# Weight products 512 columns wide in the token-major phases, and an output projection that begins inside the delta rule's last rounds

## The chip, the cores and the metric

The kernel runs on one core of one Trainium2 chip. The metric is device time in microseconds (us) of one execution of the whole program; lower is better. A TensorE clock of 1.00 in a profile means 2.4 GHz, 0.50 means 1.2 GHz.

The engines are named as the profile names them: PE (TensorE matmuls) with PEld (its loads of the stationary operand), DVE (VectorE), ACT (ScalarE), POOL (GpSimd) and SP (SyncE, which here only issues DMAs).

## The reference

256 tokens of width 1024 go through two mixers with residuals, and then through a second block.

```python
# first block, i = 0: gated DeltaNet; i = 1: short convolution
x = x + rms_norm(mixer_i(rms_norm(x, pre_norm_w[i])), post_norm_w[i])

# gated DeltaNet
qkv, z, b_logit, a_logit = split(h @ w_in)
q, k, v = split(silu(causal_depthwise_conv(qkv, conv_w)))   # 8 q/k heads, 16 v heads, all 128 wide
o = chunked_gated_delta_rule(l2_normalize(q), l2_normalize(k), v, g, beta)
y = (rms_norm(o, norm_w) * silu(z)) @ w_out                 # 2048 -> 1024

# short convolution
u, b_gate, c_gate, z = split(h @ w_in, 4)                   # 1024 -> 4 x 2048
y = (b_gate * causal_depthwise_conv(c_gate * u, conv_w) * silu(z)) @ w_out

# second block
shift, scale, gate = split(c @ w_ada + b_ada)
h = rmsnorm(x, pre_norm_g) * (1 + scale) + shift
q, k, v, z_ret, u_val, u_gate, z_conv, g_a, g_b = split(h @ w_in)
y_a = (head_groupnorm(retention(rotary(q), rotary(k), v)) * silu(z_ret)) @ w_ret_out
y_b = (silu(layernorm(conv31(u_val * sigmoid(u_gate)))) * silu(z_conv)) @ w_conv_out
x = x + gate * rmsnorm((sigmoid(g_a) * y_a + sigmoid(g_b) * y_b) @ w_out, post_norm_g)
```

All is float32, and all weights are read from HBM once.

## The kernel before

Five engine programs are written out by hand in the order in which each engine runs them. They meet only in semaphores. No scheduler orders anything.

**Weight products.** Weights come in 132 chunks of 1 MB, each 8 blocks of 128 rows by 256 columns (`[128, 8, 256]`), issued by SP (line 319) into a ring of four buffers `w_raw`. Each chunk is worked on in two halves of four row blocks. For each half ACT rounds the weights to fp32r (`w_hi`, line 848, one 128x1024 instruction), DVE subtracts (`w_lo = w_raw - w_hi`, line 1261, one 128x1024 instruction), and PE multiplies. The activations are split in the same way, so that a product is three fp32r matmuls, hi by hi, hi by lo and lo by hi (`product`, lines 458 to 462). There are four buffers each of `w_hi` and `w_lo`. A half of a chunk is 24 matmuls of 128x256. Semaphores: `lo_ready` says that a half is split, `half_done` that PE has used it (which frees the two split buffers, and a raw buffer after two halves), `bank_free` that an accumulator was read.

**Phases.** The chunks go through 14 phases in this order, with so many chunks: qkv 16, z 8, gdn_out 8, sc_in 32, sc_out 8, glu 8, qk 8, v 8, zret 8, zconv 4, gates 8, ret_out 8, conv_out 4, w_out 4. In the channel-major phases the weights are the stationary operand and the 256 tokens stream. In the token-major phases (z, gdn_out, sc_out, v, zret, w_out; 44 chunks, 2112 matmuls) the activations are stationary (128 tokens at a time) and 256 columns of weights stream. An accumulator bank holds both token halves of a 256-column block, `[2, 256]`. In the deep phases (gdn_out, sc_out: 2048 input channels) two chunks make one block. ACT reads the finished banks of z, v and zret (silu or copy to `zo` and others, line 996 for z). In gdn_out, sc_out and w_out DVE multiplies a finished bank by the norm's weight (`y_block`, line 1326) and ACT takes its squares (`y_squares`, line 901).

**Rounds.** Between z and gdn_out PE runs the delta rule in 18 rounds. The 16 heads go in four groups `p` of four (here called pairs, after NPAIR). Group `p` enters its stages in round 4, 6, 8 or 10 and runs one stage a round: state times operands, a right hand side `R` (DVE, line 1521), state updates, values `V` (ACT, line 1048), outputs, and then DVE's gated RMS norm (lines 1507, 1534, 1538, 1542), whose result `zo` is turned by PE to channel-major (`turn_y`, line 732) and split by ACT and DVE to `yT_hi` and `yT_lo` (lines 1062 and 1548). `turn_y(p)` stands in rounds 11, 13 and 15 for groups 0 to 2. Behind the rounds come gdn_out's chunk 0 (which needs groups 0 and 1 alone), `turn_y(3)`, and gdn_out's other seven chunks. The stages of a group depend on each other through PE, ACT and DVE, so that these engines wait for one another in the rounds. Raw buffer 2 lies on the memory of a state of the delta rule, so that SP loads into it (gdn_out's chunk 2) only when the last `V` is written (`vn_ready`).

**Second block.** The 31 taps of the convolution of `a` are spread over DVE's program beside the weight splits of v and zret (line 1666, 9 or 8 taps a chunk in v and 7 in zret). In zret each head's retention output and group norm run on PE, DVE and ACT too. ACT and DVE run in the order of their programs, so a split that stands behind such an operation waits for it. Beside sc_out's end stand 48 matmuls of one column for shift, scale and gate (line 762).

## Time and profile before

| | |
|---|---|
| time, three runs | 938.87, 941.65, 946.87 us; median 941.65 |
| the profiled execution | 945.75 us, of which the span is 943.8 |
| its mean granted TensorE clock | 0.968 |
| busy: PE, PEld, DVE, ACT, POOL | 95%, 94%, 73%, 54%, 5% |
| z, 8 chunks | 138.5 to 197.9 us of the span |
| the rounds | 197.9 to 254.4 |
| gdn_out, 8 chunks, with `turn_y(3)` | 254.4 to 302.2 |
| sc_out, 8 chunks | 499.6 to 545.9 |
| v and zret, 16 chunks | 654.2 to 762.4 |
| w_out, 4 chunks | 912.6 to 936.2 |

A row of the profile's groups reads: line, engine, operation, output <- inputs by the program's names (buffer numbers left out), shape, count; behind the bar the busy time in us, the mean ns of one, and the idle time of the engine just before these instructions with what ended it. For matmuls the name behind the arrow that comes first is the streaming operand and the second the stationary one. A matmul's own duration includes its way through the array, so what a stream of them costs is read from the distance of their starts, not from the duration.

### The profile page before, as it was taken

What the parts mean: (1) busy time and instruction counts of PE and PEld (TensorE: products, weight loads), DVE (VectorE), ACT (ScalarE), POOL (GpSimd) and SP (SyncE); (2) the same over time, 40 slices, a digit from 0 to 9 for tenths busy, and PEclk for the clock granted to TensorE, in tenths of its full rate; (3) what the DMA queues carried; (4) which work ended last, traced back from release to release, by engine and by line L of the source; (5) the groups of instructions that cost most, each with busy time, mean ns of one, the idle gap of its engine ahead of it and who ended that gap; (6) DMA issues with size and microseconds to landing.
All of it is one profiled execution on the core that took longest, in us unless ns stands there. A gap on an engine that the chain in (4) does not pass through costs nothing.

```text
span 943.8 us, 18534 instructions
## 1 busy us (share of the span) xinstructions
PE 898.8 (95%) x7490; PEld 884.4 (94%) x7490; DVE 691.7 (73%) x1096; ACT 511.4 (54%) x749; POOL 46.0 (5%) x48
## 2 busy tenths in 40 slices
PE   5889998999898899999999989999999989999996
PEld 5889998989897899999999989999999889999996
DVE  4676887935755667777767567899998789956873
ACT  4596875736453555556546555333346566435642
POOL 0001120112010000000000000000001120001000
PEclk9999998979999799999999979999999999999998
DMA  7834564520377257777779516555554445555431
GB/s 215 256 94 153 169 193 143 177 32 3 127 228 225 81 197 251 254 250 257 252 246 289 186 48 205 173 182 186 168 174 139 134 135 178 180 181 177 151 118 45
DMA packets 162010, 161.69 MB, mean 171 GB/s; under 512 B 17156, under 2 KB 157340, under 8 KB 161948
## 3 DMA queue, kind: packets, MB, share of 16 engines
q1 hardware_dynamic: 161947, 160.80, 53.3%
q8 instruction: 46, 0.75, 0.3%
...
## 4 chain that ended last, share of the span: by engine, by line
PE 81%; DVE 11%; ACT 5%; issue 2%; DMA 0%; SPq 0%; DVEq 0%; ACTq 0%
PE psum L460 24%; PE psum L461 23%; PE psum L462 23%; DVE w_lo L1261 4%; PE psum L688 3%; DVE cv L1666 2%; ACT w_hi L848 2%; DVE cacc L1381 1%; PE psum L558 1%; PE psum L762 1%; PE psum L527 1%; PE psum L784 1%; PE psum L570 1%; PE psum L670 1%; DMA x<-in_x_dram 0%
## 5 line engine op out<-in xcount | busy, mean ns | idle before, releaser
L1261 DVE TENSOR_TENSOR w_lo<-w_raw,w_hi 128x1024 fp32r<-128x1024 f32 x264 | 321.8, 1241 | 164.6 <-ACT w_hi L848 163.4
L848 ACT ACTIVATE w_hi<-w_raw 128x1024 fp32r<-128x1024 f32 x264 | 275.0, 1057 | 214.5 <-PE psum L462 159.1
L460 PE MATMUL psum<-hT_hi,w_hi 128*128 128x256 f32 x1216 | 350.6, 288 | 9.1 <-DVE w_lo L1261 5.0
L461 PE MATMUL psum<-hT_lo,w_hi 128*128 128x256 f32 x1216 | 347.7, 286 | 0.0
L462 PE MATMUL psum<-hT_hi,w_lo 128*128 128x256 f32 x1216 | 347.6, 286 | 0.0
L460 PEld LDWEIGHTS psum<-hT_hi,w_hi 128*128 128x128 f32 x1216 | 237.4, 195 | 10.7 <-issue 8.0
L461 PEld LDWEIGHTS psum<-hT_lo,w_hi 128*128 128x128 f32 x1216 | 237.5, 195 | 0.3 <-issue 0.2
L462 PEld LDWEIGHTS psum<-hT_hi,w_lo 128*128 128x128 f32 x1216 | 237.1, 195 | 0.0
L460 PE MATMUL psum<-w_hi,hT_hi 128*128 128x256 f32 x448 | 131.5, 294 | 0.9 <-DVE w_lo L1261 0.7
L461 PE MATMUL psum<-w_lo,hT_hi 128*128 128x256 f32 x448 | 127.6, 285 | 0.0
L462 PE MATMUL psum<-w_hi,hT_lo 128*128 128x256 f32 x448 | 127.6, 285 | 0.0
L1666 DVE SCALAR_TENSOR_TENSOR cv<-aP,par,cv 128x256 f32<-128x256 f32 x240 | 98.5, 480 | 0.0
L460 PEld LDWEIGHTS psum<-w_hi,hT_hi 128*128 128x128 f32 x448 | 86.9, 194 | 3.0 <-issue 1.7
L461 PEld LDWEIGHTS psum<-w_lo,hT_hi 128*128 128x128 f32 x448 | 86.8, 194 | 1.7 <-issue 1.7
L462 PEld LDWEIGHTS psum<-w_hi,hT_lo 128*128 128x128 f32 x448 | 86.8, 194 | 0.0
L460 PE MATMUL psum<-w_hi,yT_hi 128*128 128x256 f32 x256 | 72.7, 284 | 0.3 <-DVE w_lo L1261 0.3
L461 PE MATMUL psum<-w_lo,yT_hi 128*128 128x256 f32 x256 | 72.4, 283 | 0.0
L462 PE MATMUL psum<-w_hi,yT_lo 128*128 128x256 f32 x256 | 72.4, 283 | 0.0
L460 PEld LDWEIGHTS psum<-w_hi,yT_hi 128*128 128x128 f32 x256 | 49.1, 192 | 0.5 <-issue 0.5
L461 PEld LDWEIGHTS psum<-w_lo,yT_hi 128*128 128x128 f32 x256 | 49.1, 192 | 0.0
L462 PEld LDWEIGHTS psum<-w_hi,yT_lo 128*128 128x128 f32 x256 | 49.1, 192 | 0.0
L1381 DVE SCALAR_TENSOR_TENSOR cacc<-psum,par,cacc 128x255 f32<-128x255 f32 (+2 forms) x96 | 38.8, 476 | 1.8 <-ACT cacc L970 1.8
...
## 6 DMA issues: line engine op xcount, KB each, us to landing
...
```

The source lines that it names most:

```text
L460: pe.matmul(o, l_hi, r_hi, start=start, stop=False, skip_group_check=True)
L461: pe.matmul(o, l_hi, r_lo, start=False, stop=False, skip_group_check=True)
L462: return pe.matmul(o, l_lo, r_hi, start=False, stop=stop, skip_group_check=True)
L527: mm = pe.transpose(bank(4 + k // 2, P)[:, k % 2 * NT + t, :], xn[:, t, k * P:(k + 1) * P], ident)
L558: mm = pe.matmul(bank(b, P)[:, a, :], bgt[:, c, g:g + 1].to_broadcast([P, P]), ident, start=True, stop=True)
L570: mm = pe.matmul(bank((5, 7)[c])[:, e, :].rearrange("p (s n) -> p s n", s=2), qkvT[:, KT + 2 * p + e, cs], qk[:, :, 2 * p + e, cs], start= ...
L670: mm = pe.matmul(bank(2, 2 * BS)[lower, a, :], LT[upper, c, h, lower], Tc[upper, c * VH + h, :], start=True, stop=True)
L688: mm = pe.matmul(b[:, a, :], left(a), right(a), start=True, stop=True)
L848: act.activation(w_hi[j % 2 * 2 + h][:, :, :], raw[slot][:, h * KH2:(h + 1) * KH2, :], ACT.Copy).then_inc(hi_ready, 1)
L1261: return dve.tensor_tensor(o, whole, hi.bitcast(F32), ALU.subtract)
L1381: a = dve.scalar_tensor_tensor(out=o, in0=bank(c % 4)[:, m, 0:SEQ - s], scalar=par[:, 0, w:w + 1], in1=o, op0=ALU.mult, op1=ALU.add)
L1666: dve.scalar_tensor_tensor(out=cv[:, n, :], in0=src, scalar=w, in1=cv[:, n, :], op0=ALU.mult, op1=ALU.add).then_inc(cv_step, 1)
```

## The change

**Width.** In the six token-major phases a chunk becomes 4 row blocks by 512 columns: the same 1 MB in the same buffer (`wide`, `wide_cols`), in rows of 2 KB. A half is two row blocks, and has 12 matmuls of 128x512, one accumulator bank for each token half, where it had 24 of 128x256. So 2112 matmuls become 1056 of twice the columns; the splits on ACT and DVE keep count and shape. Two chunks make a block of 512 columns (four in gdn_out and sc_out). A finished pair of banks is read at once: silu and copy as one 128x1024 instruction in the place of two of 128x512, `y_block` and squares as two instructions of 128x512.

**Placement.** Each of the rounds 12 to 17 holds one half of gdn_out on PE (chunks 0 to 2), ahead of that round's `turn_y`. Their splits stand on ACT and DVE at the end of round 12 (chunk 1, second half), 15, 16 and 17. Chunk 3 is loaded ahead of chunk 2. `turn_y(3)` and chunks 3 to 7 follow the rounds.

**Small.** The 48 one-column matmuls write bank 0 and wait for sc_out's first block to be read.

```diff
+OUT_FROM = ROUNDS - 6
+OUT_SPLITS = [(OUT_FROM, 1, 1), (OUT_FROM + 3, 2, 0), (OUT_FROM + 4, 2, 1), (OUT_FROM + 5, 3, 0)]
+CW2 = 2 * CC
...
+            def wide_cols(w, r0, c):
+                return w[r0:r0 + KH2 * P, bass.ds(c, CW2)].rearrange("(k p) n -> p k n", p=P)
...
-            for j in range(4):
+            for j in (0, 1, 3, 2):
+                if j == 3:
+                    blocks_home()
                 if j == 2:
-                    blocks_home()
                     sp.wait_ge(vn_ready, NPAIR)
-                chunk(FIRST["gdn_out"] + j, j, cols(gdn_w_out[0], j % 2 * D, j // 2 * CC))
+                chunk(FIRST["gdn_out"] + j, j, wide_cols(gdn_w_out[0], j * (KH2 * P), 0))
...
+            def wide_half(g, h, b, a_hi, a_lo, k, start, stop, operand=None):
+
+                s = g % 2 * 2 + h
+                if operand is not None:
+                    pe.wait_ge(operand[0], operand[1] + k // 2 + h + 1)
+                pe.wait_ge(lo_ready, 2 * g + h + 1)
+                for m in range(NT):
+                    mine = slice(m * P, (m + 1) * P)
+                    for e in range(2):
+                        ka = k + 2 * h + e
+                        mm = product(psum[:, b + m, :], a_hi[:, ka, mine], a_lo[:, ka, mine], wide(w_hi[s])[:, e, :], wide(w_lo[s])[:, e, :],
+                                     start and h == 0 and e == 0, stop and h == 1 and e == 1)
+                mm.then_inc(half_done, 1)
...
+                if r >= OUT_FROM:
+                    c, h = (r - OUT_FROM) // 2, (r - OUT_FROM) % 2
+                    wide_half(FIRST["gdn_out"] + c, h, 0, yT_hi, yT_lo, c * KH2, c == 0, False, (y_op_ready, 0))
                 for p in range(NPAIR - 1):
                     if r == STAGE1[p] + 7:
                         turn_y(p)
-            pe.wait_ge(y_op_ready, 4)
-            chunk(0, FIRST["gdn_out"], 0, 0, yT_hi, yT_lo, 0, False, 0)
             turn_y(NPAIR - 1)
-            phase("gdn_out", yT_hi, yT_lo, False, deep=True, operand=(y_op_ready, KT // 2), begun=True)
+            wide_deep("gdn_out", yT_hi, yT_lo, (y_op_ready, 0), start=(ROUNDS - OUT_FROM) // 2)
...
+            pe.wait_ge(bank_free, 4 + FIRST["sc_out"] + 4)
             for a in range(ADA * KT):
-                mm = pe.matmul(psum[:, 3, a:a + 1], ada_sum[:, a // KT, a % KT * P:(a % KT + 1) * P], ones[:, 0:1], start=True, stop=True)
+                mm = pe.matmul(psum[:, 0, a:a + 1], ada_sum[:, a // KT, a % KT * P:(a % KT + 1) * P], ones[:, 0:1], start=True, stop=True)
...
-                act.wait_ge(half_done, done)
-                act.activation(zo[:, :, c * CC:(c + 1) * CC], bank(j), ACT.Silu).then_inc(bank_free, 1)
+                if j % 2:
+                    act.wait_ge(half_done, done)
+                    act.activation(zo[:, :, c // 2 * CW2:(c // 2 + 1) * CW2], psum[:, j - 1:j + 1, :], ACT.Silu).then_inc(bank_free, 2)
...
+                for at_r, j, h in OUT_SPLITS:
+                    if r == at_r:
+                        split_lo(FIRST["gdn_out"], 0, j, h)
             turn_y(NPAIR - 1)
-            chunks("gdn_out", y_halves(0))
+            chunks("gdn_out", y_halves(0), unroll=True, ahead=2)
```

**PE, end of the rounds.** Before, PE's program ends the rounds so; the last three rows are the start of gdn_out (streaming operand first: `w_hi0` are rounded weights, `w_lo0` their rests, `zo` the gated output that `turn_y` turns, `s1` the state, `PT` and `kdec` operands of the delta rule).

```order
L688 MATMUL psum<-V_137,PT_108 128x128 x4
L688 MATMUL psum<-s1_138,qkvT_106 128x128 x8
L688 MATMUL psum<-R_135,S1_124 128x128 x4
L732 MATMUL psum<-const_70,zo_107 128x128 x8
L688 MATMUL psum<-V_137,PT_108 128x128 x4
L732 MATMUL psum<-const_70,zo_107 128x128 x8
L460 MATMUL psum<-w_hi0_53,yT_hi_64 128x256
L461 MATMUL psum<-w_lo0_57,yT_hi_64 128x256
L462 MATMUL psum<-w_hi0_53,yT_lo_65 128x256
```

After, one half of gdn_out stands between `s1,qkvT` and `R,S1` of the last group, and the next behind `R,S1`. Here are the end of the first half, `R,S1`, and the start of the second (a half is four such triples).

```order
L479 MATMUL psum<-w_hi0_53,yT_hi_64 128x512
L480 MATMUL psum<-w_lo0_57,yT_hi_64 128x512
L481 MATMUL psum<-w_hi0_53,yT_lo_65 128x512
L739 MATMUL psum<-R_135,S1_124 128x128 x4
L479 MATMUL psum<-w_hi1_54,yT_hi_64 128x512
L480 MATMUL psum<-w_lo1_58,yT_hi_64 128x512
L481 MATMUL psum<-w_hi1_54,yT_lo_65 128x512
```

Behind the second half stand `turn_y(1)` and `V,PT`, then two halves, `turn_y(2)`, two halves, and `turn_y(3)`; the two rows of `V,PT` and `turn_y` above have kept their order among themselves.

**DVE, round 12.** Before, DVE goes from the last `R` straight to the gated norm of group 2 (`osq` the squares, `o_ss` their sums).

```order
L1526 TENSOR_TENSOR qS0_139<-psum,qS0_139 128x512
L1521 SCALAR_TENSOR_TENSOR R_135<-psum,nbeg_77,qkvT_106 128x128 x4
L1507 TENSOR_REDUCE o_ss_95<-osq1_142 128x4
L1509 TENSOR_TENSOR zo_107<-qS0_139,zo_107 128x512
L1534 SCALAR_TENSOR_TENSOR o_ss_95<-o_ss_95,epsq_81 128x4 x2
```

After, a weight split stands between them. On ACT the matching `w_hi3` stands behind the scaling of `qS1` and ahead of the square root of `o_ss` and of `V`.

```order
L1589 TENSOR_TENSOR qS0_139<-psum,qS0_139 128x512
L1584 SCALAR_TENSOR_TENSOR R_135<-psum,nbeg_77,qkvT_106 128x128 x4
L1322 TENSOR_TENSOR w_lo3_60<-w_raw1_50,w_hi3_56 128x1024
L1570 TENSOR_REDUCE o_ss_95<-osq1_142 128x4
L1572 TENSOR_TENSOR zo_107<-qS0_139,zo_107 128x512
L1597 SCALAR_TENSOR_TENSOR o_ss_95<-o_ss_95,epsq_81 128x4 x2
```

**DVE, rounds 15 to 17.** Before, the gated norm of the last group runs without a break to the last `yT_lo`.

```order
L1534 SCALAR_TENSOR_TENSOR o_ss_95<-o_ss_95,epsq_81 128x4 x2
L1548 SCALAR_TENSOR_TENSOR yT_lo_65<-psum,nw_col_72,yT_hi_64 128x512 x2
L1538 RECIPROCAL o_rs_96<-o_rs_96 128x2x4
L1542 TENSOR_TENSOR zo_107<-zo_107,o_rs_96 128x2x512
L1548 SCALAR_TENSOR_TENSOR yT_lo_65<-psum,nw_col_72,yT_hi_64 128x512 x2
```

After, one split stands ahead of the reciprocal and the last `zo`, and two behind it, ahead of the last `yT_lo`.

```order
L1597 SCALAR_TENSOR_TENSOR o_ss_95<-o_ss_95,epsq_81 128x4 x2
L1611 SCALAR_TENSOR_TENSOR yT_lo_65<-psum,nw_col_72,yT_hi_64 128x512 x2
L1322 TENSOR_TENSOR w_lo0_57<-w_raw2_51,w_hi0_53 128x1024
L1601 RECIPROCAL o_rs_96<-o_rs_96 128x2x4
L1605 TENSOR_TENSOR zo_107<-zo_107,o_rs_96 128x2x512
L1322 TENSOR_TENSOR w_lo1_58<-w_raw2_51,w_hi1_54 128x1024
L1322 TENSOR_TENSOR w_lo2_59<-w_raw3_52,w_hi2_55 128x1024
L1611 SCALAR_TENSOR_TENSOR yT_lo_65<-psum,nw_col_72,yT_hi_64 128x512 x2
```

## Rows read from the trace of the kernel before

**Rows 1.** The page: busy times, the last chain by engine, two costliest groups.

```profile
PE 898.8 (95%) x7490; PEld 884.4 (94%) x7490; DVE 691.7 (73%) x1096; ACT 511.4 (54%) x749; POOL 46.0 (5%) x48
...
PE 81%; DVE 11%; ACT 5%; issue 2%; DMA 0%; SPq 0%; DVEq 0%; ACTq 0%
...
L1261 DVE TENSOR_TENSOR w_lo<-w_raw,w_hi 128x1024 fp32r<-128x1024 f32 x264 | 321.8, 1241 | 164.6 <-ACT w_hi L848 163.4
L848 ACT ACTIVATE w_hi<-w_raw 128x1024 fp32r<-128x1024 f32 x264 | 275.0, 1057 | 214.5 <-PE psum L462 159.1
```

**Rows 2.** Busy by stretch: us, PE, PEld, DVE, ACT, POOL, PEclk, DMA share, GB/s.

```profile
138.50:197.90 59.40, 56.89 (x458) 56.68 (x456) 47.17 (x91) 33.68 (x65) 4.50 (x3) 0.94 0.50 142
197.90:254.40 56.50, 50.55 (x697) 46.99 (x696) 31.93 (x74) 29.69 (x77) 9.40 (x16) 0.85 0.07 21
254.40:302.20 47.80, 47.45 (x395) 47.08 (x393) 26.98 (x29) 21.73 (x34) 2.67 (x1) 1.00 0.80 251
499.60:545.90 46.30, 46.30 (x389) 46.30 (x388) 31.09 (x39) 24.05 (x35) 0.00 (x0) 1.00 0.70 226
654.20:762.40 108.20, 107.46 (x825) 101.33 (x824) 94.61 (x177) 55.90 (x65) 7.65 (x6) 1.00 0.47 155
912.60:936.20 23.60, 23.44 (x194) 23.04 (x192) 10.19 (x11) 8.01 (x18) 0.00 (x0) 1.00 0.01 1
```

**Rows 3.** PE timeline (start, us, engine, line): fp32r products, fp32 scores, one-column matmuls.

```profile
758.39 0.28 PE L461 MATMUL psum<-w_lo,hT_hi 128*128 128x256 f32 x1
758.51 0.28 PE L462 MATMUL psum<-w_hi,hT_lo 128*128 128x256 f32 x1
...
80.15 1.89 PE L570 MATMUL psum<-qkvT 128*128 128x256 f32 x8
...
545.76 2.74 PE L762 MATMUL psum<-const,ada_sum 128*128 128x1 f32 x24
```

**Rows 4.** PE lines by form: fp32 matmuls of 256 and of 512 columns.

```profile
L570 PE MATMUL psum<-qkvT 128*128 128x256 f32 x32 | 7.6, 379 | 0.0
...
L796 PE MATMUL psum<-vt,st 128*128 128x512 f32 x16 | 8.2, 592 | 0.0
```

**Rows 5.** Timeline of z's start on PE and z's last silu on ACT.

```profile
146.94 1.84 PE L545 MATMUL psum<-const,sq 128*128 128x1 f32 x8 [2.51 <-ACT sq L952]
...
198.10 0.60 ACT L996 ACTIVATE zo<-psum 128x512 f32<-128x512 f32 x1 [1.75 <-PE psum L462]
```

**Rows 6.** Timeline of the last rounds: PE, ACT, DVE.

```profile
247.83 1.13 PE L688 MATMUL psum<-R,S 128*128 128x128 f32 x8 [2.26 <-DVE R L1521]
...
247.22 1.12 ACT L1044 ACTIVATE qS<-psum,eg 128x128 f32<-128x128 f32 x4
249.29 0.58 ACT L1048 ACTIVATE V<-psum 128x512 f32<-128x512 f32 x1
...
247.59 0.68 DVE L1507 TENSOR_REDUCE o_ss<-osq 128x4 f32<-128x512 f32 x1
248.91 0.24 DVE L1534 SCALAR_TENSOR_TENSOR o_ss<-o_ss,epsq 128x4 f32<-128x4 f32 x2
258.80 1.22 DVE L1542 TENSOR_TENSOR zo<-zo,o_rs 128x1024 f32<-128x1024 f32 x1
```

**Rows 7.** Waits of DVE's w_lo from 654.3 to 721.8: total us, times, longest.

```profile
DVE w_lo L1261 <- ACT w_hi L848: 4.6, 9, 0.8
```

**Rows 8.** Timeline of zret: DVE's split at two heads; PE at zconv's start.

```profile
724.40 3.22 DVE L1261 TENSOR_TENSOR w_lo<-w_raw,w_hi 128x1024 fp32r<-128x1024 f32 x2 [2.46 <-ACT w_hi L848]
740.24 2.05 DVE L1261 TENSOR_TENSOR w_lo<-w_raw,w_hi 128x1024 fp32r<-128x1024 f32 x1 [2.46 <-ACT w_hi L848]
...
773.96 0.39 PE L460 MATMUL psum<-hT_hi,w_hi 128*128 128x256 f32 x1 [2.30 <-DVE w_lo L1261]
```

**Rows 9.** Lines by form: y's squares and y's product, before the change.

```profile
L901 ACT ACTIVATE junk<-psum 128x256 f32<-128x256 f32 x16 | 6.0, 381 | 24.5 <-DVE xn L1326 24.5
...
L1326 DVE TENSOR_TENSOR xn<-psum,row 128x512 f32<-128x512 f32 x8 | 5.5, 691 | 9.4 <-PE psum L462 9.4
```

More of the change, by code:

```diff
@@ L318, in chunk, with phase @@
                     sp.wait_ge(lo_ready, g * 2 - 2 * (RING - 1))
-                sp.dma_start(raw[slot][:, :, :], src).then_inc(raw_ready[slot], 16)
-            def phase(name, where, with_ada=False, start=0):
+                o = raw[slot][:, :, :] if src.shape[-1] == CC else wide(raw[slot])
+                sp.dma_start(o, src).then_inc(raw_ready[slot], 16)
+            def phase(name, where, with_ada=False, start=0, of=cols):
                 g0 = FIRST[name]
@@ L444, in _ @@
             phase("conv_out", lambda i, j: (w_conv_out_2[0], 0, j * CC))
[L445 removed]
+            phase("w_out", two_pieces(w_out_2[0], 0), of=wide_cols)
             for t in range(NT):
@@ L496, in phase, with step @@
                     pe.wait_ge(*operand)
-                def step(i, i_beside=None, start=0):
-                    for j in range(start, 4):
+                def step(i, i_beside=None):
+                    for j in range(4):
                         if deep:
@@ L510, in phase @@
                         step(i)
-                elif begun:
-                    step(0, start=1)
-                    loop(pe, COUNT[name] // 4 - 1, lambda i: step(i + 1))
                 elif loop_beside is not None:
@@ L626, in beside_z @@
                         mm.then_inc(k_turned, 1)
-            phase("z", hT_hi, hT_lo, False, beside=beside_z)
+            wide_phase("z", hT_hi, hT_lo, beside=beside_z)
             def halves_of(e):
@@ L785, in scores @@
                     mm.then_inc(sco_done, 1)
-            phase("v", hT_hi, hT_lo, False, beside=scores)
+            wide_phase("v", hT_hi, hT_lo, beside=scores)
             def weighted_sums(c):
@@ L799, in weighted_sums @@
                 mm.then_inc(ro_done, 1)
-            phase("zret", hT_hi, hT_lo, False, beside=weighted_sums)
+            wide_phase("zret", hT_hi, hT_lo, beside=weighted_sums)
             def turn_two(c):
@@ L852, in split_ahead, with chunks @@
                 split_hi(g0, i, j + 2, 0)
-            def chunks(name, each=None, unroll=False):
+            def chunks(name, each=None, unroll=False, ahead=0):
                 g0 = FIRST[name]
@@ L1269, in split_lo, with chunks @@
                 part_lo(w_lo[s][:, :, :], raw[j % RING][:, h * KH2:(h + 1) * KH2, :], w_hi[s][:, :, :]).then_inc(lo_ready, 1)
-            def chunks(name, each=None, unroll=False, before_last=None):
+            def chunks(name, each=None, unroll=False, before_last=None, ahead=0):
                 g0 = FIRST[name]
@@ L1561, in _ @@
                         turn_y(p)
+                for at_r, j, h in OUT_SPLITS:
+                    if r == at_r:
+                        split_lo(FIRST["gdn_out"], 0, j, h)
             turn_y(NPAIR - 1)
-            chunks("gdn_out", y_halves(0))
+            chunks("gdn_out", y_halves(0), unroll=True, ahead=2)
             post_norm(0, "gdn_out")
```

89 lines of the change are left out of this document (60 added, 29 removed).

## The prediction

> **What bounds the kernel now.** I read the page first: its busy times, and the chain that ended last. PE is busy for 898.8 of 943.8 us and makes 81% of the last chain, DVE 11%, DMA 0% [rows 1]. So the path runs through PE nearly everywhere, and the question is in which stretches a shorter PE would show. For that I read the busy times by stretch [rows 2]. In gdn_out, sc_out and w_out PE is busy throughout at a granted clock of 1.00, and DVE for two thirds of the time or less: PE alone sets their length. In z the mean clock is 0.94; at two levels, 2.4 and 1.2 GHz, this is 2 x 0.06 x 59.4 = 7 us at the lower one. They lie at its start, around the place where PE waited 2.51 us for ACT's squares [rows 5]. In the rounds the clock is 0.85, about 17 us at the lower level, and PE waits for other engines in them. In v and zret DVE is busy for 94.6 of 108.2 us: here a second engine is close behind.
>
> Then I read what one product costs. Two fp32r products of 256 columns start 758.51 - 758.39 = 0.120 us apart [rows 3]. A half of 24 takes 2.88 us, a chunk 5.76, and gdn_out's 47.8 and sc_out's 46.3 us are 8 such chunks (46.1) with `turn_y(3)` or a little start time.
>
> **The price of a 512-column product.** No fp32r matmul in this trace is 512 wide, so I bound it. Eight plain fp32 matmuls of 256 columns took 1.89 us, the last of them about its mean of 0.379, so they start (1.89 - 0.379) / 7 = 0.216 apart [rows 3, 4]; two of 512 (16 in 8.2 us, as eight pairs) start 8.2 / 8 - 0.592 = 0.43 apart [rows 4]. So plain fp32 costs 0.84 ns a column, within a percent of two cycles at 2.4 GHz (0.833), and leaves 0.216 - 0.213 = 0.003 us beside the streaming. An fp32r product at one cycle a column streams 256 columns in 0.107 us, and 0.013 of its 0.120 is something else. What? With one column to stream, 24 matmuls with their loads took 2.74 us, at most 0.114 each [rows 3]: about the price of the stationary load. At 256 columns load and stream are equally long, and each disturbs the other; where the stream is 0.213 the load hides under it, and 0.003 is left. This gives three prices for 512 columns:
> - A, 0.216 us: the surplus comes from the load, which then hides as it does under the equally long fp32 stream.
> - B, 0.2267 us: the 0.0133 stays with each matmul, whatever its width.
> - C, 0.240 us: the surplus is per column, and nothing is won.
>
> I take A, because the row with the same stream length and the same 128x128 f32 load shows it. B and C stay as ends of the range. A chunk of 24 wide products then costs less by 24 x (0.240 - 0.216) = 0.576 us in A, 24 x 0.0133 = 0.32 in B, nothing in C.
>
> The Trainium skill ("TensorE: Matmul & The Clock Gate", Back-to-back issue gap) gives columns / 2.4 + 2.5 ns for an isolated matmul, 216 ns at 512, which would be A's sum; for 256 it gives 109, where the row shows 120, so the trace disagrees with it at the very width that is to be replaced. Its section Step-by-step: what each phase is for says that a stationary load has a read port of its own and takes nothing from the running matmul; by that rule the surplus is not the load's, and the sum would be nearer to B's. The equal lengths of load and stream at 256 in the rows speak against this, but no row here excludes it.
>
> **The change, phase by phase.** I start from the profiled execution, 945.75 us, which is 4.1 above the median of 941.65, and subtract the 4.1 at the end.
>
> z. Wide halves are worth nothing in chunk 0, whose end waits for squares, and little in the cold stretch behind it. So 6.5 of 8 chunks count: 6.5 x 0.576 = 3.7. ACT's last silu of z is now of two banks: 128x512 took 0.60 [rows 5], and 128x1024 takes 1.06 as in the split of weights [rows 1], so the rounds' first reader gets `zo` about 0.45 later. The earlier silus hide: a pair of banks is wanted again two chunks (10.4 us) later. z: -3.3.
>
> Rounds and gdn_out. Six halves move into the rounds, 6 x 2.59 = 15.6 us of PE work. It would be a clear gain if PE only waited there, but the known waits are short, and the splits they need go on the solve's path. I walk the new order with the durations of before.
> - Half 0 begins when PE has done `s,qkvT` (247.83 - 2.26 = 245.6) and ends at 248.2, 0.3 late, in the place of the wait of 2.26 for `R` [rows 6]. `R,S` and half 1 follow, and `turn_y(1)` comes to about 252.5.
> - ACT's split stands behind the scaling of `qS` (ends 248.34) and takes 1.06, to 249.4; DVE's takes 1.24, to 250.6. DVE's norm of group 2 was over at 248.91 + 0.24 = 249.15 and is 1.56 us long (from 247.59) [rows 6]; now it ends at 252.2, 3.05 later. ACT's square root and `V` stand behind it: `V` starts at 252.35 in the place of 249.29 [rows 6]. This is the hidden cost of the placement. Everything of the last group hangs on that `V`.
> - PE then runs `V,PT` to 253.9, and half 2 when `yT_lo` of group 1 is there, 254.4 to 257.0. Half 3 goes to 259.6, `turn_y(2)` to 260.5. On DVE the last norm ends at 259.5, `yT_lo` of group 2 at 262.2 (it waits for PE's late `turn_y(2)`), a split at 263.7, and the last `zo` runs from 263.9 to 265.1. Before it ran from 258.80 to 260.02 [rows 6]. Half 4 begins at 263.7, half 5 ends at 269.0, `turn_y(3)` at 269.9, and the first `yT_lo` of it is there at 271.0.
> - Ten halves are left: 10 x 2.59 = 25.9, to 296.9, where gdn_out ended at 302.2 before.
>
> That is 5.3 us, of which 8 x 0.576 = 4.6 is the width: placing six halves in the rounds nets under 1 us in this walk, since PE waits some 3 us ahead of half 4 for work that the splits delayed. Behind gdn_out the last block is read in more time: before, `xn` of 0.69 and two squares of 0.38, 1.45 us; now two `xn` of 0.69 and one more square of 128x512 (0.58, as `V`), 1.96 [rows 6, 9]: +0.5. Together -4.8.
>
> sc_out. All eight chunks are PE's: -4.6. Its longer tail lies beside the 48 one-column matmuls; their new wait is for a block read half a phase earlier.
>
> v and zret. PE would save 0.576 a chunk, but DVE is next. From 654.3 to 721.8 DVE waits for ACT's `w_hi` only nine times, 4.6 us in all [rows 7]: a faster PE takes these away, about 4.4, and then DVE is the bound. From 724.40 on every head is a loop through DVE and ACT of 740.24 - 724.40 = 15.84 us, with 2.46 of wait in it [rows 8]; PE waits there already (2.30 at zconv's start) and would wait more. So -4.4 with A. With B, some 8.75 chunks up to 724 x 0.32 = 2.8, under the cap.
>
> w_out. Four chunks, 2.3; operands are now waited for in four steps in the place of two, worth at most 0.3 of 23.6 - 4 x 5.76 = 0.56; the longer tail costs 0.5. -2.1.
>
> Longer DMA rows and the new order of two loads cost nothing: the DMAs are no part of the chain [rows 1] and moved 251 GB/s in gdn_out [rows 2] where 16 halves in 42 us would need 200. Without that cover, chunk 3 would come late by one load.
>
> Sum for A: -3.3 - 4.8 - 4.6 - 4.4 - 2.1 = -19.2, so 926.55, and less 4.1, **922.5 us**. Rounding and the walk make it 919 to 926.
>
> **Rivals.**
> - B. z -1.6, rounds and gdn_out -3.2, sc_out -2.6, v and zret -2.8, w_out -1.1: -11.3, so 930.4 (927 to 933).
> - C, the width does nothing. z +0.4, rounds and gdn_out -0.8, w_out +0.2: -0.2, 941.5. For it: no row shows fp32r faster per column. Against it: the stream at 0.107 and the fp32 rows.
> - The halves hide wholly in the rounds: the last `zo` stays at 260.02, `turn_y(3)` and its first `yT_lo` end at 261.1, and gdn_out at 287.0: 9.9 less than A, 912.6. For it: `V` may get ahead, and the cold 17 us of the rounds may run at 2.4 GHz with PE kept busy. Against it: DVE's program puts the split ahead of the norm.
> - Slower: a wide fp32r product falls towards plain fp32's 0.43 [rows 4]. The point that decides is where 1056 products cost 9.4 us more than the 2112 do: 2 x 0.120 + 9.4 / 1056 = 0.249 us. At 0.27 they cost 31.7 more, 973. For it: each instruction streams twice as much and no row shows fp32r at that width. Against it: per column fp32r streams at 0.47 ns in 256 columns, far from 0.84. A new cold stretch ahead of half 4 (3 us idle, then half speed) costs some 2.5 and decides only together with C.
>
> **How the numbers follow.** Chances: A 0.47, B 0.25, C 0.15, wholly hidden 0.05, slower 0.08. The time predicted is A's. The range 917 to 941 leaves out the hidden case, the slower one, and half of C, together 0.20. A measurement of this kernel can tell about 1% from no change, so faster means below 932.2: A, the hidden case and 0.6 of B, 0.67. Within 1%: 0.4 of B and C, 0.25. Slower: 0.08.
>
> **What would show it.** The start distance of the 512-column products in sc_out decides between 0.216, 0.227 and 0.240. sc_out of 41.7 us confirms it. In the rounds, the last `V` some 3 us later and PE waiting ahead of half 4 confirm the walk; a gdn_out that ends near 287 refutes it. In v DVE busy nearly throughout, and in zret heads still 15.84 us apart, confirm the cap; heads closer together refute it. I am wrong most simply if the surplus of 0.013 is not the load's.

## The result

The changed kernel takes 940.71 us (median of 20 runs, 936.52 to 942.13) where the kernel before takes 946.85 (median of 20, 938.35 to 948.84). The ratio is 0.9945, with a 95% interval of 0.9927 to 0.9963: a gain of 0.55%, some 5 us. Of the three runs of before that the prediction had (938.87, 941.65 and 946.87), two are among the four lowest of these twenty; the forecast of 922.5 was a ratio of 0.980 to their median. So the gain came, at about a quarter of its forecast size by the ratios, and at a third (6.4 of 19.2 us) on the profiled executions.

The profiled execution took 939.38 us against 945.75, 6.4 less. Its page, in the lines that answer to [rows 1]:

```profile
PE 887.4 (95%) x6434; PEld 827.5 (88%) x6434; DVE 690.8 (74%) x1096; ACT 507.7 (54%) x713; POOL 46.0 (5%) x48
...
PE 78%; DVE 11%; ACT 6%; SPq 2%; issue 2%; DMA 1%; DVEq 0%; ACTq 0%
...
L1322 DVE TENSOR_TENSOR w_lo<-w_raw,w_hi 128x1024 fp32r<-128x1024 f32 x264 | 321.6, 1241 | 153.8 <-ACT w_hi L901 152.6
L901 ACT ACTIVATE w_hi<-w_raw 128x1024 fp32r<-128x1024 f32 x264 | 274.0, 1057 | 230.9 <-PE psum L481 181.0
```

PE has 1056 instructions less and is busy for 11.4 us less; the splits are what they were. Most of this time left the span, but not all. The busy times by stretch, columns as in [rows 2] (z; rounds with gdn_out; sc_out; v with zret; w_out; and two cold stretches):

```profile
139.00:196.30 57.30, 54.51 (x266) 45.83 (x264) 47.16 (x91) 32.92 (x61) 4.51 (x3) 0.94 0.53 155
196.30:301.30 105.00, 97.44 (x898) 84.94 (x896) 57.93 (x102) 50.36 (x102) 12.03 (x17) 0.90 0.35 120
499.60:543.10 43.50, 43.50 (x194) 35.90 (x193) 30.14 (x38) 22.54 (x27) 0.00 (x0) 1.00 0.68 232
652.00:759.40 107.40, 105.03 (x443) 82.38 (x442) 95.80 (x180) 53.55 (x55) 7.61 (x6) 0.98 0.48 157
907.30:929.00 21.70, 21.70 (x98) 17.88 (x96) 9.40 (x10) 6.95 (x10) 0.00 (x0) 1.00 0.00 1
201.30:218.40 17.10, 17.10 (x226) 15.79 (x225) 5.93 (x16) 5.91 (x18) 2.34 (x4) 0.50 0.01 2
266.20:269.60 3.40, 3.40 (x9) 2.62 (x9) 2.09 (x2) 0.00 (x0) 0.00 (x0) 0.50 0.24 76
```

Against [rows 2] z is 2.1 us shorter, sc_out 2.8 and w_out 1.9, but v with zret only 0.8. Rounds and gdn_out did not get shorter at all: 105.0 us where [rows 2] has 56.5 + 47.8 = 104.3. Their mean clock is 0.90; over the two stretches of [rows 2] together it was 0.92.

The price of a wide product stands in PE's timeline in sc_out:

```profile
508.76 0.39 PE L480 MATMUL psum<-w_lo,yT_hi 128*128 128x512 f32 x1
508.99 0.40 PE L481 MATMUL psum<-w_hi,yT_lo 128*128 128x512 f32 x1
509.22 0.39 PE L479 MATMUL psum<-w_hi,yT_hi 128*128 128x512 f32 x1
509.45 0.39 PE L480 MATMUL psum<-w_lo,yT_hi 128*128 128x512 f32 x1
509.68 0.39 PE L481 MATMUL psum<-w_hi,yT_lo 128*128 128x512 f32 x1
509.90 0.39 PE L479 MATMUL psum<-w_hi,yT_hi 128*128 128x512 f32 x1
```

Five distances in 1.14 us are 0.228. From chunk to chunk 24 products take 5.43 to 5.49 us in sc_out; 5.44 are 0.2267 each. That is price B, not A (0.216) nor C (0.240).

And the rounds: the start of the last `R` on DVE before and after, `V` on ACT after, then PE and DVE after, to be read against [rows 6]:

```profile
246.56 1.12 DVE L1521 SCALAR_TENSOR_TENSOR R<-psum,nbeg,qkvT 128x128 f32<-128x128 f32 x4
...
247.37 1.12 DVE L1584 SCALAR_TENSOR_TENSOR R<-psum,nbeg,qkvT 128x128 f32<-128x128 f32 x4
...
252.97 0.58 ACT L1104 ACTIVATE V<-psum 128x512 f32<-128x512 f32 x1
...
248.97 1.05 PE L739 MATMUL psum<-R,S 128*128 128x128 f32 x8
252.60 1.03 PE L783 MATMUL psum<-const,zo 128*128 128x128 f32 x8
253.60 1.16 PE L739 MATMUL psum<-V,PT 128*128 128x128 f32 x8
260.54 1.04 PE L783 MATMUL psum<-const,zo 128*128 128x128 f32 x8
264.79 0.47 PE L479 MATMUL psum<-w_hi,yT_hi 128*128 128x512 f32 x1 [3.22 <-DVE w_lo L1322]
274.13 0.50 PE L479 MATMUL psum<-w_hi,yT_hi 128*128 128x512 f32 x1 [1.13 <-DVE yT_lo L1611]
...
261.90 1.41 DVE L1611 SCALAR_TENSOR_TENSOR yT_lo<-psum,nw_col,yT_hi 128x512 fp32r<-128x512 f32 x2 [2.11 <-ACT yT_hi L1118]
263.42 1.23 DVE L1322 TENSOR_TENSOR w_lo<-w_raw,w_hi 128x1024 fp32r<-128x1024 f32 x1
264.79 1.23 DVE L1605 TENSOR_TENSOR zo<-zo,o_rs 128x1024 f32<-128x1024 f32 x1
```

The last `zo` starts at 264.79 where it started at 258.80. PE, done with `turn_y(2)`, waits 3.22 us for half 4's split, the clock falls to 0.50 (from 266.2 to 269.6), and half 6 starts at 274.13; the walk had 271.0.

### The profile page after: what moved, and what is told of

Its sections match the earlier page's. It is cut to its first block, busy times and chain, and to the rows that moved or that the text cites. A ratio compares the mean times of both kernels' runs of the same rounds, so it can differ in the third digit from the quotient of the medians.

```text
span 937.4 us, 16308 instructions
## 1 busy us (share of the span) xinstructions
PE 887.4 (95%) x6434; PEld 827.5 (88%) x6434; DVE 690.8 (74%) x1096; ACT 507.7 (54%) x713; POOL 46.0 (5%) x48
## 3 DMA queue, kind: packets, MB, share of 16 engines
q1 hardware_dynamic: 139419, 160.80, 52.8%
## 4 chain that ended last, share of the span: by engine, by line
PE 78%; DVE 11%; ACT 6%; SPq 2%; issue 2%; DMA 1%; DVEq 0%; ACTq 0%
PE psum L479 23%; PE psum L480 23%; PE psum L481 23%; DVE w_lo L1322 4%; PE psum L739 3%; DVE cv L1732 2%; ACT w_hi L901 2%; DMA w_raw<-in_gdn_w_in_dram 1%; DVE cacc L1444 1%; PE psum L815 1%; PE psum L609 1%; PE psum L837 1%; PE psum L621 1%; PE psum L721 1%; PE psum L578 0%
## 5 line engine op out<-in xcount | busy, mean ns | idle before, releaser
L479 PE MATMUL psum<-w_hi,hT_hi 128*128 128x512 f32 x224 | 93.0, 415 | 2.4 <-DVE w_lo L1322 2.4
L481 PE MATMUL psum<-w_hi,hT_lo 128*128 128x512 f32 x224 | 88.7, 396 | 0.0
L480 PE MATMUL psum<-w_lo,hT_hi 128*128 128x512 f32 x224 | 88.7, 396 | 0.0
L479 PE MATMUL psum<-w_hi,yT_hi 128*128 128x512 f32 x128 | 51.1, 399 | 4.5 <-DVE w_lo L1322 3.2
L479 PEld LDWEIGHTS psum<-w_hi,hT_hi 128*128 128x128 f32 x224 | 43.0, 192 | 13.3 <-DVE w_lo L1322 3.2
L480 PEld LDWEIGHTS psum<-w_lo,hT_hi 128*128 128x128 f32 x224 | 43.1, 193 | 10.1 <-issue 1.7
L481 PEld LDWEIGHTS psum<-w_hi,hT_lo 128*128 128x128 f32 x224 | 42.9, 191 | 9.4
L480 PE MATMUL psum<-w_lo,yT_hi 128*128 128x512 f32 x128 | 50.5, 394 | 0.0
L481 PE MATMUL psum<-w_hi,yT_lo 128*128 128x512 f32 x128 | 50.4, 394 | 0.0
L479 PE MATMUL psum<-yT_hi,w_hi 128*128 128x256 f32 x128 | 36.7, 287 | 0.3 <-DVE w_lo L1322 0.3
```

Of the source, the lines that this page charges most:

```text
L479: pe.matmul(o, l_hi, r_hi, start=start, stop=False, skip_group_check=True)
L480: pe.matmul(o, l_hi, r_lo, start=False, stop=False, skip_group_check=True)
L481: return pe.matmul(o, l_lo, r_hi, start=False, stop=stop, skip_group_check=True)
```

## The experiments

Two questions were open: which part of the change was worth what (and why placement gave nothing), and what the 0.0133 us is that a wide product keeps. Times are ratios to the kernel before on the same chip. For the rounds I count from the start of the last `R` on DVE; these distances repeat within a few hundredths from kernel to kernel, while `R` itself moves by some us from execution to execution.

### Width alone: e1_width

```diff
-                if r >= OUT_FROM:
-                    wide_half(FIRST["gdn_out"] + c, h, ...)
...
+            for h in range(2):
+                wide_half(FIRST["gdn_out"], h, 0, yT_hi, yT_lo, 0, True, False, (y_op_ready, 0))
             turn_y(NPAIR - 1)
...
-OUT_SPLITS = [...]
+OUT_SPLITS = []
```

> The width alone: wide chunks in all six phases, but gdn_out's first chunk behind the rounds and the others behind turn_y(3), as in the kernel before; no early split. In the trace of the changed kernel a 512-column product costs 0.2267 us (a chunk 5.44), and the six early halves held up the last group: its zo began at 264.8 in the place of 258.8. If the placement costs time, as my walk has it, the last zo is back near 259 to 260, gdn_out ends near 299 of the span and the whole is 1 to 3 us faster than the changed kernel (ratio to before 0.991 to 0.994). If the placement pays for itself (rival), this kernel is 3 us or more slower than the changed one (ratio 0.998). The cold stretch in the rounds (0.50 from 201.3 to 218.4, before to 214.7) should be as long as in the changed kernel if the wide z causes it, since both kernels run the same program up to there.

Ratio 0.9946 (0.9916 to 0.9975), where 0.991 to 0.994 was expected: as fast as the changed kernel. The last `zo` is back (12.0 us behind `R`; 17.4 in the changed kernel, 12.2 before). gdn_out ends 52.8 us behind `R`, in the changed kernel 53.9: against e1 the placement of the changed kernel costs 1 us there, and in the time of the whole nothing that these runs can tell. It was neither a gain nor the cause of the whole loss.

### Placement alone: e2_place

```diff
-                        mm = product(psum[:, b + m, :], ..., wide(w_hi[s])[:, e, :], wide(w_lo[s])[:, e, :], ...)
+                        for n in range(2):
+                            part = slice(n * CC, (n + 1) * CC)
+                            mm = product(psum[:, b + m, part], ..., wide(w_hi[s])[:, e, part], wide(w_lo[s])[:, e, part], ...)
```

> The placement and the wide chunks alone: every 128x512 product is issued as two of 128x256, so PE has the 2112 matmuls of before, at 0.120 us if their pace depends on the width alone. By the theory that the width gives 0.32 us a chunk and the placement nothing, this is 8 to 10 us slower than the changed kernel, ratio to before 1.002 to 1.005. By the rival that the gain of the changed kernel comes from the placement it is within 2 us of the changed kernel (0.9945).

Ratio 1.0021 (0.9996 to 1.0045). With 256-column products nothing is left of the gain; sc_out is 46.0 us long again. So all of the change's gain is the width, and chunks in 2 KB rows with six halves placed in the rounds are worth nothing that these runs can tell.

### A later split: e3_late

```diff
-OUT_SPLITS = [(OUT_FROM, 1, 1), ...]
+OUT_SPLITS = [(OUT_FROM + 1, 1, 1), ...]      # ACT; the other three entries as they were
+DVE_SPLITS = [(OUT_FROM + 2, 1, 1), ...]
```

> The changed kernel with one edit: the split of chunk 1's second half stands behind V on ACT (end of round 13) and behind the last qS on DVE (end of round 14), so it can no longer hold up the last V. If that split set the delay, as my walk says, V starts near 250 (it was 252.97), the last zo near 261.5 to 262 (264.8), and the time falls by about 3 us (ratio 0.991). If PE itself is the cause (half 0, R,S, half 1 and turn_y(1) end at 253.6, just when V was there), V starts early but V,PT still starts near 253.6, the last zo moves by under 1 us, and the time stays within 1 us of the changed kernel.

Ratio 0.9967 (0.9938 to 0.9995). ACT, PE and DVE around the last `V` (`R` at 244.77):

```profile
247.50 0.58 ACT L1105 ACTIVATE V<-psum 128x512 f32<-128x512 f32 x1
...
249.99 1.04 PE L784 MATMUL psum<-const,zo 128*128 128x128 f32 x8
250.86 1.06 PE L740 MATMUL psum<-V,PT 128*128 128x128 f32 x8
258.85 1.03 PE L784 MATMUL psum<-const,zo 128*128 128x128 f32 x8
...
260.20 1.41 DVE L1612 SCALAR_TENSOR_TENSOR yT_lo<-psum,nw_col,yT_hi 128x512 fp32r<-128x512 f32 x2 [2.88 <-ACT yT_hi L1119]
261.72 1.23 DVE L1323 TENSOR_TENSOR w_lo<-w_raw,w_hi 128x1024 fp32r<-128x1024 f32 x1
263.10 1.23 DVE L1606 TENSOR_TENSOR zo<-zo,o_rs 128x1024 f32<-128x1024 f32 x1
```

`V` starts 2.7 us behind `R`, as before the change, so the split did hold it up by 2.9. But `V,PT` starts 6.1 behind `R`, as in the changed kernel (6.2): in PE's program it stands behind half 1 and `turn_y(1)`. And DVE waits 2.88 us for the `yT_hi` of `turn_y(2)`, which stands behind two halves, with the last `zo` in its program behind that. There were two delays of equal length beside each other, and taking one away shows nothing.

### Four early halves: e4_four

Half 1 behind `V,PT`, halves 2 and 3 behind `turn_y(2)`, late splits; chunk 2 after the rounds.

```diff
+BEFORE_TURN, AFTER_TURN = {OUT_FROM: (0, 0), OUT_FROM + 2: (0, 1)}, {OUT_FROM + 3: (1, 0), OUT_FROM + 4: (1, 1)}
...
+OUT_SPLITS = [(OUT_FROM + 1, 1, 1), (OUT_FROM + 5, 2, 0), (OUT_FROM + 5, 2, 1), (OUT_FROM + 5, 3, 0)]   # ACT
+DVE_SPLITS = [(OUT_FROM + 2, 1, 1), (OUT_FROM + 5, 2, 0), (OUT_FROM + 5, 2, 1), (OUT_FROM + 5, 3, 0)]
```

> Another placement: four early halves in the place of six. Half 0 fills PE's wait for the last R, half 1 stands behind V,PT, halves 2 and 3 behind turn_y(2); splits behind V as in the kernel with the late split, and chunk 2's splits behind the last zo. If it is the place of the early halves that cost the time, turn_y(1) starts near 250, the last zo near 259 to 260.5, turn_y(3) follows without a wait, gdn_out ends near 294.5 to 296 (changed kernel 301.2), and the time is 5 to 7 us below the changed kernel (ratio 0.987 to 0.989). If early halves cannot pay at all, it is within 2 us of the kernel with the width alone.

Ratio 0.9879 (0.9844 to 0.9915), median 933.41: some 6 us below the changed kernel, as expected. PE:

```profile
248.12 1.05 PE L741 MATMUL psum<-R,S 128*128 128x128 f32 x8
249.00 1.04 PE L785 MATMUL psum<-const,zo 128*128 128x128 f32 x8
249.88 1.15 PE L741 MATMUL psum<-V,PT 128*128 128x128 f32 x8
253.63 1.04 PE L785 MATMUL psum<-const,zo 128*128 128x128 f32 x8
260.09 1.09 PE L785 MATMUL psum<-const,zo 128*128 128x128 f32 x8
```

No row has a wait. `R` starts at 246.51. The solve runs at the pace of before (last `zo` 12.3 behind `R`) with four halves done inside it, and gdn_out ends 47.4 us behind `R`, 6.5 earlier than in the changed kernel. Fewer early halves, in the right places, gain more.

### Two single steps back: e8_turn and e9_split

Both start from e4_four. e8 puts half 2 ahead of `turn_y(2)` again; e9 puts the split of chunk 1's second half back to round 12 on ACT and DVE. The edits, against e4_four and shortened:

```diff
-{OUT_FROM: (0, 0), OUT_FROM + 2: (0, 1)}, {OUT_FROM + 3: (1, 0), OUT_FROM + 4: (1, 1)}
+{OUT_FROM: (0, 0), OUT_FROM + 2: (0, 1), OUT_FROM + 3: (1, 0)}, {OUT_FROM + 4: (1, 1)}      # e8
...
-OUT_SPLITS = [(OUT_FROM + 1, 1, 1), ...]
-DVE_SPLITS = [(OUT_FROM + 2, 1, 1), ...]
+OUT_SPLITS = [(OUT_FROM, 1, 1), ...]      # e9
+DVE_SPLITS = [(OUT_FROM, 1, 1), ...]
```

> e4_four with one edit: half 2 stands ahead of turn_y(2) on PE, not behind it. Counted from the start of the last R: in e4_four V,PT starts at +3.4, turn_y(2) at +7.1, the last zo at +12.3, turn_y(3) at +13.6 and gdn_out's last product at +47.35; in the changed kernel +6.2, +13.2, +17.4, +24.6 and +53.9. If a half ahead of turn_y delays DVE's yT_lo and with it the last zo behind it in DVE's program, turn_y(2) moves to +9.8, the last zo to about +13.1, turn_y(3) to +14.4, the end to +48.2: 0.8 us for this half. If DVE has room, the last zo stays at +12.3 and the end at +47.4.

> e4_four with the other edit: the split of chunk 1's second half stands where the changed kernel has it, ahead of V on ACT and of the gated norm on DVE (round 12). By my walk V moves from +2.7 to +5.6 behind the last R, V,PT from +3.4 to +6.2, the last zo from +12.3 to about +14.5, and the last product from +47.35 to about +50, 2.6 us. If this split cost nothing once PE's order is right (it cost nothing in the changed kernel, where taking it away moved V by 2.9 us and the last zo not at all), the end stays at +47.4.

Each profiled execution, in us behind the start of its last `R` (whose own start is the first column):

| | R starts at | V | V,PT | turn_y(2) | last zo | turn_y(3) | gdn_out's last product |
|---|---|---|---|---|---|---|---|
| before | 246.56 | 2.7 | 3.9 | 7.0 | 12.2 | 13.7 | 55.4 |
| changed | 247.37 | 5.6 | 6.2 | 13.2 | 17.4 | 24.6 | 53.9 |
| e1_width | 241.59 | 2.7 | 3.5 | 6.8 | 12.0 | 13.2 | 52.8 |
| e2_place | 247.42 | 5.6 | 6.4 | 13.5 | 17.8 | 25.1 | 56.0 |
| e3_late | 244.77 | 2.7 | 6.1 | 14.1 | 18.3 | 25.5 | 54.8 |
| e4_four | 246.51 | 2.7 | 3.4 | 7.1 | 12.3 | 13.6 | 47.4 |
| e8_turn | 244.32 | 2.7 | 3.4 | 9.8 | 12.7 | 14.0 | 47.8 |
| e9_split | 246.29 | 5.6 | 6.2 | 10.0 | 14.8 | 16.3 | 49.8 |

e8 costs 0.4 us (DVE had half of the 0.8 to spare), e9 costs 2.5, as walked. With PE's order out of its way the split's price shows: 2.9 us at `V`, where the prediction said 3.06, and 2.5 of them at the end. Ratios 0.9833 (0.9785 to 0.9881) and 0.9891 (0.9853 to 0.9930) are too wide to tell these apart; the distances behind `R` do it.

### What the surplus is: e5_probe

Shortened, with the number of the form behind each line:

```diff
+                probe = (g - FIRST["sc_out"]) // 2 if FIRST["sc_out"] <= g < FIRST["sc_out"] + 8 else 0
+                if probe == 1:    # the two token halves, so the two banks, in turn
+                    for n, (a, w) in enumerate(((a_hi, w_h), (a_hi, w_l), (a_lo, w_h))):
+                        for m in range(NT):
+                            mm = pe.matmul(psum[:, b + m, :], a[:, ka, m * P:(m + 1) * P], w, ...)
...
+                mine = slice(m * P, m * P + P // 2)         # probe 2
+                ops = [o.bitcast(F32) for o in ops]         # probe 3
```

> What the 0.0133 us beside the streaming is. The changed kernel with three other forms of the product in sc_out, a form for two chunks: chunks 0 and 1 as they are (0.2267 us a product), 2 and 3 with the two token halves in turn, so that no two matmuls running write one accumulator bank behind each other, 4 and 5 with a stationary operand of 64 columns (the other 64 tokens of each half are left out), 6 and 7 with both operands taken as plain fp32. If the surplus is the load of the stationary operand, as my step A said, the 64-column form has half the load and costs about 0.220, the others 0.227 and 0.427 + 0.013 = 0.440. If it is the accumulation into one bank, the form in turn costs 0.216. If it belongs to every fp32r matmul whatever its operands, the first three stay at 0.2267 and plain fp32 costs 0.430.

One product of each of the three forms and the next of its kind (a row "x2" holds two):

```profile
510.73 0.39 PE L522 MATMUL psum<-w_hi,yT_hi 128*128 128x512 f32 x1
510.95 0.62 PE L522 MATMUL psum<-w_lo,yT_hi 128*128 128x512 f32 x2
...
522.07 0.39 PE L479 MATMUL psum<-w_hi,yT_hi 128*64 128x512 f32 x1
522.29 0.40 PE L480 MATMUL psum<-w_lo,yT_hi 128*64 128x512 f32 x1
522.53 0.39 PE L481 MATMUL psum<-w_hi,yT_lo 128*64 128x512 f32 x1
...
532.42 1.02 PE L479 MATMUL psum<-w_hi,yT_hi 128*128 128x512 f32 x2
533.28 1.02 PE L480 MATMUL psum<-w_lo,yT_hi 128*128 128x512 f32 x2
```

The whole takes 968.11 us, since the plain fp32 chunks are longer, and half of the tokens are left out of two chunks; only the pace is read from it. Over a chunk, first start to last: banks in turn 5.213 / 23 = 0.2267; 64-column stationary 5.290 / 23 = 0.230; plain fp32 9.87 / 23 = 0.429 a record. So the surplus does not come from adding into one bank twice in a row, and it does not follow the length of the load: with half the load it is 0.003 larger, not smaller. Plain fp32 leaves 0.429 - 0.4267 = 0.0024 a record (two cycles a column at 2.4 GHz are 0.4267), fp32r 0.0133 at 256 and at 512 columns alike. It comes with each fp32r matmul, whatever its width. No run has a matmul without a load of its own, so a fixed part of the load is not excluded; it would have to be smaller in plain fp32, where each record has a load too. What the engine does in it stays open.

The last two rows show something that I had read wrongly: a plain fp32 matmul stands in the trace as two records, 0.86 us for both. The order in the section on the change has `R,S1 128x128 x4` where [rows 6] has x8; the [rows 4] that I took for matmuls of 0.216 us are halves of one. The 0.43 us of the rival "slower" is half of one too.

The Trainium skill ("TensorE: Matmul & The Clock Gate", Step-by-step: what each phase is for) says that loading the next stationary operand takes no read bandwidth from the running matmul. The 64-column form agrees (0.230 against 0.2267), and this is the rule that the prediction set against its step A.

### The clock: e6_busy, e7_busy2, e10_after_busy, e11_before_busy

In the profiles PE has long stretches at 0.50. Behind both norms and in the first 20 us of the rounds these differ from kernel to kernel, so I kept PE busy there: 24 products nobody reads ahead of sc_in's norm, the 48 one-column matmuls widened to 128 columns (the extra columns are not read), and in e7, e10 and e11 also nine 384-column plain fp32 matmuls in the first four rounds. e6 and e7 are e4_four with fillers, e10 the changed kernel, e11 the kernel before.

Shortened:

```diff
+            keep_busy(24, 0, yT_hi)
             pre_norm(1)
...
-                mm = pe.matmul(psum[:, 0, a:a + 1], ada_sum[...], ones[:, 0:1], ...)
+                mm = pe.matmul(psum[:, 0, a:a + P], ada_sum[...], ones, ...)
...
+                if r == 0:
+                    keep_warm(3, 1)
+                elif r < 4:
+                    keep_warm(2, 3)
                 if r < 8:
                     level5_w(r)
```

> What the low clock behind the two norms costs. The kernel with four early halves, and in addition PE kept busy where it waits for a norm: 24 products of 512 columns into a free bank behind gdn_out, whose results nobody reads, and the 48 one-column matmuls behind sc_out widened to 128 columns (same results in the columns that are read). In e4_four the clock was 0.50 from 299.5 to 309.7 and from 538.4 to 555.5; sc_in began at 306.15 and glu at 549.77, so their first 3.6 and 5.7 us ran at half speed. If the low clock comes from PE's waiting there, both stretches vanish or shrink, and the time falls by 1.8 + 2.9 = 4.7 us and some tenths in the norms' transposes, to about 928.5 (ratio to before 0.982). If the clock falls for another reason the time stays at 933 to 934.

> The same with fillers in the first four rounds too: 3 and then 2 each of 384-column fp32 matmuls (0.32 us) ahead of level 5, where PE waits for DVE. In the kernels so far the clock is 0.50 for 10 to 17 us from the 4th to the 7th us of the rounds on; 3.4 us more of it cost the changed kernel 2.2 us against before. If tiny matmuls and waits let the clock fall there, the stretch vanishes and 17.1 x 0.65 = 11 us are saved at most, less up to 2.9 us of fillers that do not fit in the waits: 6 to 10 us below e6. If the fillers only cost their time, it is 1 to 3 us slower than e6.

> The changed kernel with the fillers of e7_busy2: in the first four rounds, behind gdn_out and behind sc_out, so that the clock falls less in those three stretches. Runs of the changed kernel had a mean granted clock of 0.963, those of before 0.969. If that difference, and not a fault in the sum for B, ate the rest of B's gain, this kernel and the kernel before with the same fillers (e11) differ by 9 to 11 us (ratio of the two 0.988 to 0.991), and this one comes to about 937. If the sum for B is too large by itself, they differ by 5 to 6 us, as the two kernels without fillers do (ratio 0.9945).

> The kernel before with the same fillers in the same three places (256-column products, old placement). If the low clock behind the norms and in the rounds costs the kernel before as much as e4_four (3.7 us between 933.4 and 929.7), it comes to about 943, ratio 0.996. If it was mostly spared, it stays at 946 (ratio 1.000). Beside e10 it gives the worth of the change with the clock held up in both.

| | ratio to before | 95% interval | median us |
|---|---|---|---|
| e4_four | 0.9879 | 0.9844 to 0.9915 | 933.41 |
| e6_busy | 0.9839 | 0.9798 to 0.9880 | 931.46 |
| e7_busy2 | 0.9826 | 0.9786 to 0.9866 | 929.70 |
| changed | 0.9945 | 0.9927 to 0.9963 | 940.71 |
| e10_after_busy | 0.9880 | 0.9841 to 0.9918 | 932.80 |
| e11_before_busy | 0.9974 | 0.9941 to 1.0007 | 939.96 |

The stretch by stretch view of the rounds' start, of e4_four and then of e7_busy2 (columns as in [rows 2]), and the second round's two fillers in e7_busy2:

```profile
200.50:217.60 17.10, 17.10 (x226) 15.79 (x224) 6.01 (x17) 5.83 (x17) 2.34 (x4) 0.50 0.01 2
...
201.00:218.00 17.00, 16.88 (x353) 14.65 (x352) 8.12 (x23) 8.97 (x28) 2.34 (x4) 1.00 0.01 3
...
197.77 1.56 PE L584 MATMUL psum<-const 128*128 128x384 f32 x4
```

With nine fillers the clock stays at 1.00. From z's end to the last `R` the rounds then take 47.5 us, in e4_four 51.2, with the fillers' own time in the 47.5. That time is more than I had reckoned: two fillers stand as four records, so each takes some 0.64 us of PE, not 0.32. Taking out 17.1 us at half clock this way gives back 3.7, less than the 6 to 10 that I expected; PE is not alone on the path there. e6 was expected at 928.5 and came to 931.46: behind the norms its stretches at 0.50 are shorter than in e4_four (about 3.4 and 6.8 us for 10.2 and 17.1), but not gone. e7's median is 1.8 us below e6's, with intervals that overlap.

In the changed kernel the fillers gain 0.65% (e10 against the changed kernel, intervals apart); e10 came to 932.80 us where about 937 was expected. In the kernel before they gain nothing that is shown: e11's interval reaches 1.0007. With fillers in both, the change is worth 0.9880 / 0.9974 = 0.9906, about 9 us, where it is worth 5 without. That is a hint and no proof. e11's executions spread from 938.46 to 947.90 us, at clocks of 0.989 to 0.978; the medians of e10 and e11 are 7.2 us apart. And the fillers did not make the clock alike. e11's profile has time at 0.50 around the end of the rounds, where e10's has none:

```profile
247.50:258.00 10.50, 7.96 (x41) 7.80 (x42) 6.63 (x15) 4.45 (x12) 0.00 (x0) 0.67 0.63 199
```

From the last `R` to gdn_out's last product e11 takes 57.7 us and e10 52.3.

## Why the prediction was wrong, step by step

**The step that failed: the price of a 512-column product.** "I take A, because the row with the same stream length and the same 128x128 f32 load shows it." The row was half of a plain fp32 matmul, and plain fp32 leaves 0.0024 us beside its streaming where fp32r leaves 0.0133 (e5). Load and stream being equally long at 256 columns was a coincidence that I read as a cause; half the load did not help. By rival B, which had the right price, the sum is -11.3 in the place of -19.2. That is 8 of the 13 us between forecast and measured on the profiled executions. The measured ratio lies inside the stated range (917 to 941 is 0.974 to 0.999 of 941.65), because that range takes in B and half of C; it says nothing for A.

**Stage by stage.** From the first product of a stage to the first of the next, profiled executions:

| | A | B | measured |
|---|---|---|---|
| up to z | 0 | 0 | +0.5 |
| z, to its last product | -3.3 | -1.6 | -2.1 |
| rounds, gdn_out and its norm | -4.8 | -3.2 | +1.3 |
| sc_in | 0 | 0 | +0.3 |
| sc_out and its norm | -4.6 | -2.6 | -1.9 |
| glu, qk | 0 | 0 | -0.2 |
| v and zret | -4.4 | -2.8 | -0.9 |
| zconv to conv_out | 0 | 0 | -2.1 |
| w_out to the end | -2.1 | -1.1 | -1.1 |

B holds in z and w_out to half a us, and in sc_out up to its last product (2.6 shorter; its tail is 0.6 longer). Of the 4.9 us that it misses in all, 4.5 lie in rounds and gdn_out.

In v and zret B misses by 1.9 us, and 2.1 come back behind them; most of both is the clock. PE, then the stretches at low clock, after and before:

```profile
753.60 0.50 PE L479 MATMUL psum<-w_hi,hT_hi 128*128 128x512 f32 x1 [1.97 <-DVE w_lo L1322]
...
754.20:757.70 3.50, 3.50 (x10) 2.75 (x9) 3.50 (x9) 0.12 (x1) 0.00 (x0) 0.51 0.86 285
...
774.00:778.00 4.00, 4.00 (x21) 4.00 (x22) 4.00 (x6) 2.58 (x4) 1.05 (x1) 0.57 0.66 225
```

Before, the low stretch lies in zconv, behind the wait of 2.30 (which [rows 8] puts at zconv's start; it is 11.5 us behind zconv's first product, at 762.47). After, it lies at the end of zret. The other profiles bear this out. In e1, e3, e4 and e6 it lies in zconv, and v and zret take 105.7 us, 2.5 less than before; in e5, e7 and e10 it lies in zret, and they take 107.3 as in the changed kernel. From zconv's first product to ret_out's it is 77.1 to 77.2 us in the first four and 74.8 to 74.9 in the others. So 2.5 is what the width gave here, near B's 2.8.

**Rounds and gdn_out: the walk was right, its clock was not.** It put `V` 3.06 later and it came 2.9 later, counted from `R`; it put the last `zo` 5.1 later, and it came 5.2 later, counted from `R`; PE's wait ahead of half 4, "some 3 us", was 3.22. That early halves net next to nothing is shown by e1 and e2. Only the cause was incomplete: I gave it to the split, and PE's own order (half 1 ahead of `V,PT`, two halves ahead of `turn_y(2)`) was just as long (e3, e4). What the walk left out is the clock. It came from the trace of before, where the rounds' long cold stretch ended at 214.7; after, it went on to 218.4:

```profile
214.70:218.40 3.70, 3.70 (x75) 3.55 (x70) 2.22 (x8) 1.79 (x6) 2.29 (x4) 1.00 0.02 7
```

This is before; the row of after from 201.3 to 218.4 is above, all at 0.50. PE had left z 1.6 us earlier than before and reached the last `R` 0.8 us later. The length of this stretch varies among executions: 17.1, 13.6, 10.3, 17.1 and 10.2 us in the changed kernel, e1, e3, e4 and e5, which share their program up to there. So the runs do not tie it to the change. The cold stretch at half 4 cost 1.35 us (half 4 to half 5 in 4.07 in the place of 2.72); I had priced it as a rival, and it belonged in the sum, because the 3 us of waiting did. With the 2.4 us up to the last `R` that makes 3.75 of the 4.5 us that B misses here.

**Two smaller terms.** sc_out's longer tail does not hide for certain: from its last product to glu 13.75 us against 13.11 before, but 13.14 in e1 with the same code; open. In v and zret DVE is busy for 95.8 of 107.4 us, and its waits for `w_hi` in v shrank from 4.6 us to 2.3. At price B the cap of 4.4 us is not reached, so no run tests it. zret's loop stayed as forecast:

```profile
719.87 3.19 DVE L1322 TENSOR_TENSOR w_lo<-w_raw,w_hi 128x1024 fp32r<-128x1024 f32 x2 [2.46 <-ACT w_hi L901]
735.69 3.18 DVE L1322 TENSOR_TENSOR w_lo<-w_raw,w_hi 128x1024 fp32r<-128x1024 f32 x2 [2.46 <-ACT w_hi L901]
```

15.8 us a head with 2.46 of wait in it, as in [rows 8].

**What remains between B and the runs.** B says 1.2%, the runs 0.55%. The mean granted clock is 0.963 over the 20 runs of the changed kernel and 0.970 over the 64 runs of the kernel before that stand beside the experiments. Straight lines through time against clock in these runs give 939.8 and 948.6 us at the same clock of 0.964: 8.8 us apart, near B less the rounds, and near the 9 us of e10 against e11. The slopes differ, so at 0.970 they are 7.5 apart. So the likeliest place of the missing 4 us is more time at 1.2 GHz; this is argued and not shown. Among the kernels, e2 with 256-column products has 0.969 and e1, e3 and e4 with wide ones 0.965 to 0.967, which points to the width and not to the placement, by little more than the scatter. Why wide products should leave the clock lower is not shown.

The rival "slower" did not occur, and "wholly hidden" is refuted by the wait of 3.22; e4 shows that its idea works with four halves.
